# ScalarE's high parts ahead of its exponentials, and unread products on TensorE at the changes of stage

## The edit

Two things are done. In ScalarE's list of an attention, `between(i - 1)` (the copy of a slot and the high part) stands ahead of the exponentials of job i, not behind them. Beside it the sparse layers' order is moved: the second half of the queries becomes the last slot before the attention (the weights are laid out to match) and is no longer waited for before the first scores; the gated convolution's parts are both made in step 8, and the first output slot is taken in step 9 instead of 10; the compressed keys and values are made on VectorE ahead of the maxima of step 5 instead of at the end of that step.

The other thing is `keep_busy`: products of 128 x 512 of a constant tile with itself, into a bank of PSUM that is free, which nobody reads. There are 33 of them in the change to the first sparse layer, 12 in each change to the feed-forward, the second sparse layer and the router (and 4 more in the last), and 16, 14 and 4 in the routing.

```diff
+        BUSY = {2: (22, 11, L_IN[0] + 2), 3: (0, 12, FFN_IN + 2), 4: (0, 12, L_IN[1] + 2), 5: (0, 12, None)}
+        G_ALL = sum(1 for s in g_slots if s % 3 == 2)
...
+            def keep_busy(n, j, free):
+
+                pe.wait_ge(g_free[j], free)
+                steady = small[:, :, :, :, :].rearrange("p k a b c -> p (k a b c)")
+                for _ in range(n):
+                    pe.matmul(g_ps[j][:, :], steady[:, 0:P], steady[:, 0:512], start=True, stop=True, skip_group_check=True)
+
+            def keep_busy_before(n, s):
+
+                keep_busy(n, s % 3, g_nth[s])
...
             def begin(i, first, second=None):
 
                 every, low, high = range(KD), range(4), range(4, KD)
+                early, late, s = BUSY.get(i, (0, 0, None))
+                if early:
+                    keep_busy_before(early, s)
                 for b in range(2):
                     turn_rows_of(i, 0, b)
+                if late and s is not None:
+                    keep_busy_before(late, s)
+                elif late:
+                    keep_busy(late, 2, G_ALL)
...
                     first(0, every)
+                    keep_busy(4, 2, G_ALL)
...
             begin(5, narrow_part(5, HF, NE))
...
+            keep_busy(16, 2, G_ALL)
             pe.wait_ge(upto_in, 16)
             pe.wait_ge(m_on, 1)
...
+            keep_busy(14, 2, G_ALL)
             pe.wait_ge(m_sel, 4)
             pe.wait_ge(m_tlo, NT)
             for q in range(4):
                 gather(q, a_ps[q])
+            keep_busy(4, 2, G_ALL)
...
# ScalarE, attention
+                    if i:
+                        between(i - 1)
                     if i < len(jobs):
                         exps(i, 0)
                     if 2 <= i < len(jobs) + 2:
                         copy_odd(i - 2)
                     if i < len(jobs):
                         exps(i, 1)
-                    if i:
-                        between(i - 1)
...
# the order of the sparse layers
-I_KC, I_Q, I_KS, I_W1, I_U, I_C, I_B = 1, 2, 4, 5, 9, 11, 13
+I_KC, I_Q, I_KS, I_W1, I_U, I_C, I_B = 1, (2, 4), 3, 5, 9, 11, 13
...
-        STEP_ROWS, STEP_GELU, STEP_KV, STEP_TAPS, STEP_PARTS, STEP_OUT = 2, 3, 4, (6, 7), (8, 9), (10, 11)
+        STEP_GELU, STEP_KV, STEP_TAPS, STEP_OUT = 3, 4, (6, 7), (9, 11)
...
-                for s in (s0, s0 + I_Q, s0 + I_Q + 1, s0 + I_KS):
+                for s in (s0, s0 + I_Q[0], s0 + I_KS):
                     pe.wait_ge(g_free[s % 3], g_nth[s] + 1)
...
# ScalarE and VectorE, sparse layers: both gated parts in step 8 (m == I_B + 1), not in steps 8 and 9
+                        if m == I_B + 1:
+                            for j in range(2):
...
# VectorE, attention
+                    if i in before:
+                        before[i]()
                     if i < len(jobs):
                         largest(i, jobs[i])
...
-                attention(pairs_sparse(l), A_L[l], None, between)
+                attention(pairs_sparse(l), A_L[l], None, between, {STEP_KV + 1: keys_and_values})
```

More of the change, by code:

```diff
@@ L947, in _ @@
                 begin(2 + 2 * l, token_part(2 + 2 * l, s0), gates_part(2 + 2 * l, l))
-                for s in (s0 + I_KC, s0 + I_Q):
+                for s in (s0 + I_KC, s0 + I_Q[0]):
                     rows_slot(s)
                 fold_rows(l)
-                for s in (s0 + I_Q + 1, s0 + I_KS):
+                for s in (s0 + I_KS, s0 + I_Q[1]):
                     rows_slot(s)
@@ L997, in between @@
                     if i == STEP_GELU:
+                        s = s0 + I_Q[1]
+                        pe.wait_ge(g_free[s % 3], g_nth[s] + 1)
                         turn_rows()
@@ L1323, in _ @@
                 act.activation(xs[:, :, 0, :], xc_all, ACT.Copy).then_inc(xc_hi_done, 1)
-                copy_slot(s0 + I_Q, sq[:, 0:2, :])
+                copy_slot(s0 + I_Q[0], sq[:, 0:2, :])
                 act.wait_ge(rows_folded, l + 1)
@@ L1327, in _ @@
                                ACT.Sigmoid).then_inc(gates_done, 1)
-                copy_slot(s0 + I_Q + 1, sq[:, 2:4, :])
                 s = s0 + I_KS
@@ L1337, in _ @@
                 ahead(s)
+                copy_slot(s0 + I_Q[1], sq[:, 2:4, :])
                 def gelus():
@@ L1364, in between @@
                             continue
+                        if m == I_B + 1:
+                            for j in range(2):
+                                act.wait_ge(g_free[(s0 + I_B + j) % 3], g_nth[s0 + I_B + j] + 1)
+                                act.activation(y_hi[:, 4 + 2 * j:6 + 2 * j, :],
+                                               part[:, j, :].rearrange("p (a b) -> p a b", a=2), ACT.Copy).then_inc(c_hi, 1)
                         if m == I_W1 + 3:
@@ L1368, in between @@
                         ahead(s0 + m)
[L1369 to L1374, removed]
                 def group_copy(g):
@@ L1709, in select, with attention @@
                         dve.tensor_scalar(sel[:, t, e, :], iota, r, None, ALU.is_equal).then_inc(m_sel, 1)
-            def attention(jobs, a0, group_out, between):
+            def attention(jobs, a0, group_out, between, before={}):
                 most, total = tiny[:, 0:16], tiny[:, 16:32]
@@ L1954, in _ @@
                 dve.tensor_tensor(xs[:, :, 1, :], xc_all, xs[:, :, 0, :].bitcast(F32), ALU.subtract).then_inc(xc_split, 1)
-                for m in range(I_Q, I_W1):
+                for m in range(I_Q[0], I_W1):
                     ahead(s0 + m)
@@ L1996, in between @@
                             gated_taps(s, ps, 2 * (m - I_B))
-                        ahead(s)
[L1998 to L2009, removed]
+                        if m == I_B + 1:
+                            for j in range(2):
+                                dve.wait_ge(c_hi, 2 * l + j + 1)
+                                dve.tensor_tensor(y_lo[:, 4 + 2 * j:6 + 2 * j, :],
+                                                  part[:, j, :].rearrange("p (a b) -> p a b", a=2),
+                                                  y_hi[:, 4 + 2 * j:6 + 2 * j, :].bitcast(F32), ALU.subtract).then_inc(c_lo, 1)
@@ L2010, in between, with keys_and_values @@
+                        ahead(s)
                     if i in STEP_TAPS:
                         taps(2 * STEP_TAPS.index(i))
[L2012 to L2016, removed]
+                def keys_and_values():
+                    j, _ = kv_turn(l)
+                    dve.wait_ge(kv_full, l + 1)
+                    dve.tensor_scalar(kc2[:, :], g_ps[j][:, 0:30], vec[:, V_B2K + l:V_B2K + l + 1], None,
+                                      ALU.add).then_inc(kc_done, 1)
+                    for h in range(4):
+                        rows = slice(32 * h, 32 * h + 32)
+                        ins = dve.tensor_tensor(
+                            vcb[rows, :, h // 2, HD * (h % 2):HD * (h % 2) + HD],
+                            g_ps[j][rows, 128:256].rearrange("p (a b) -> p a b", a=2),
+                            vec[rows, V_B2V + 64 * l:V_B2V + 64 * (l + 1)].unsqueeze(1).to_broadcast([32, 2, HD]), ALU.add)
+                    ins.then_inc(g_free[j], 1)
@@ L2200, in lay_out @@
         small.append(gt)
-        w.append(in_slots(np.concatenate([vs, vw, kc, vc, q, ks, kw], 1)))
+        w.append(in_slots(np.concatenate([vs, vw, kc, vc, q[:, :256], ks, kw, q[:, 256:]], 1)))
         for kind in range(2):
```

## The computation

```python
x = first_block(x, ...)              # even_layer, odd_layer, rms_norm
h = layer_norm(x, ln_in_g, ln_in_b)
for l in range(DEPTH):               # DEPTH = 2
    # hybrid_mixer: z = h @ w_in -> q, kc, vc, ks, vs, kw, vw, gates, u, bg, cg
    #   kc_c, vc_c = compress(kc), compress(vc)      (two products with a gelu between)
    #   o_attn = g0 * cmp_attention + g1 * sel_attention + g2 * win_attention
    #   o_conv = bg * conv(cg * u);  return concat(o_attn, o_conv) @ w_o
    m = hybrid_mixer(h, w_in[l], ...)
    h = layer_norm(ALPHA * h + m, ln1_g[l], ln1_b[l])
    f = swiglu(h, ...) if l % 2 == 0 else moe_swiglu(h, moe_router, ...)
    h = layer_norm(ALPHA * h + f, ln2_g[l], ln2_b[l])
```

## Baseline

| | us |
|---|---|
| median of 3 executions (1506.56 to 1507.90) | 1506.97 |
| the profiled execution, its own time | 1507.06 |
| its span in the trace | 1504.9 |
| TensorE products, busy (92% of the span) | 1382.6 |
| VectorE busy (65%) | 981.1 |
| ScalarE busy (50%) | 756.0 |
| GpSimd busy (7%) | 99.8 |

### Profiler output for the unedited kernel

How to read it: one execution, slowest core, us unless ns; L and a number is a source line. 1 busy time by engine, 2 the same in 40 slices (tenths; PEclk the granted TensorE clock), 3 DMA queues, 4 the chain that set the end, 5 groups by cost and what they waited for, 6 DMA issues and landing times.

```text
span 1504.9 us, 22452 instructions
## 1 busy us (share of the span) xinstructions
PE 1382.6 (92%) x9010; PEld 1230.8 (82%) x9010; DVE 981.1 (65%) x1354; ACT 756.0 (50%) x913; POOL 99.8 (7%) x112
## 2 busy tenths in 40 slices
PE   5999999999999887788999998698799999999995
PEld 5998988789988786678999887686688788888884
DVE  5446456565765566466544466566688889898887
ACT  3455467334323246433433326642377677677672
POOL 0000022100002110000222010001100000000000
PEclk9999999999999989899999999898699999999998
DMA  6543433446533543224654544413398998998995
GB/s 246 182 165 131 149 114 113 168 154 215 192 140 115 207 168 141 98 106 150 214 184 180 196 159 162 159 61 119 142 360 321 349 338 309 354 340 339 329 336 224
DMA packets 43673, 305.82 MB, mean 203 GB/s; under 512 B 4864, under 2 KB 5120, under 8 KB 7744
## 3 DMA queue, kind: packets, MB, share of 16 engines
q1 hardware_dynamic: 41328, 295.69, 53.3%
q0 software_dynamic: 2256, 8.88, 1.7%
HBM read 303.51 MB, written 1.05 MB: 202 GB/s over the span
## 4 chain that ended last, share of the span: by engine, by line
PE 68%; DVE 11%; ACT 9%; issue 6%; DMA 4%; POOL 1%; DVEq 0%; POOLq 0%; SPq 0%; ACTq 0%
PE g_ps L555 16%; PE g_ps L557 15%; PE g_ps L556 15%; ACT w_hi L1164 5%; PE a_ps L555 4%; DMA raw<-w_dram 4%; PE a_ps L557 4%; PE a_ps L556 4%; PE a_ps L560 4%; DVE w_lo L1486 3%; PE a_ps L564 2%; PE o_ps L560 2%; ACT prob L1196 2%; DVE tiny L1533 1%; DVE x L1617 1%
## 5 line engine op out<-in xcount | busy, mean ns | idle before, releaser
L1486 DVE TENSOR_TENSOR w_lo<-raw,w_hi 128x2048 fp32r<-128x2048 f32 x240 | 549.1, 2292 | 298.2 <-ACT w_hi L1164 292.2
L1164 ACT ACTIVATE w_hi<-raw 128x2048 fp32r<-128x2048 f32 x240 | 459.3, 1914 | 228.0 <-PE a_ps L557 78.9
L555 PE MATMUL g_ps<-w_hi,x_hi 128*128 128x256 f32 (+1 forms) x720 | 246.9, 343 | 17.9 <-DVE x_lo L1583 13.0
L555 PE MATMUL g_ps<-x_hi,w_hi 128*128 128x256 f32 x880 | 252.9, 287 | 0.0
L556 PE MATMUL g_ps<-x_lo,w_hi 128*128 128x256 f32 x880 | 250.0, 284 | 0.0
L557 PE MATMUL g_ps<-x_hi,w_lo 128*128 128x256 f32 x880 | 249.9, 284 | 0.0
L557 PE MATMUL g_ps<-w_hi,x_lo 128*128 128x256 f32 (+1 forms) x720 | 241.5, 335 | 0.0
L556 PE MATMUL g_ps<-w_lo,x_hi 128*128 128x256 f32 (+1 forms) x720 | 241.0, 335 | 0.0
L555 PEld LDWEIGHTS g_ps<-x_hi,w_hi 128*128 128x128 f32 x880 | 170.0, 193 | 4.6 <-issue 4.3
L556 PEld LDWEIGHTS g_ps<-x_lo,w_hi 128*128 128x128 f32 x880 | 170.0, 193 | 0.0
L557 PEld LDWEIGHTS g_ps<-x_hi,w_lo 128*128 128x128 f32 x880 | 169.8, 193 | 0.0
(11 more groups left out here) (285 smaller groups left out, 1994.5 us busy)
## 6 DMA issues: line engine op xcount, KB each, us to landing
raw<-w_dram SPq DMA_DIRECT2D x279, 1024.0 KB, 4.9
arena<-rows_dram POOLq DMA_DIRECT2D x3, 1024.0 KB, 5.7
x<-x_dram SPq DMA_DIRECT2D x2, 512.0 KB, 6.9
extra<-extra_dram POOLq DMA_DIRECT2D x1, 1024.0 KB, 5.5
extra<-rows_dram POOLq DMA_DIRECT2D x2, 512.0 KB, 4.1
y_spare<-rows_dram POOLq DMA_DIRECT2D x4, 256.0 KB, 4.6
out_dram<-x SPq DMA_DIRECT2D x2, 512.0 KB, 2.7
extra<-gains_dram SPq DMA_DIRECT2D x1, 512.0 KB, 4.7
```

Of the source, the lines that this page charges most:

```text
L555: pe.matmul(ps, lh, rh, start=start, stop=False, skip_group_check=True)
L1164: act.activation(w_hi[w_place(s)][:, :], raw[PLACE[s]][:, :], ACT.Copy).then_inc(hi_done, 1)
L1486: dve.tensor_tensor(w_lo[w_place(s)][:, :], raw[PLACE[s]][:, :], w_hi[w_place(s)][:, :].bitcast(F32), ALU.subtract).then_inc(lo_done, 1)
```

## On the chip

The kernel now needs 3.9% less time.

The kernel with the change takes 1447.53 us (median of 4 executions, 1447.21 to 1451.49) against 1507.43 us for the kernel before on the same chip: a ratio of 0.9606, 95% interval [0.9586, 0.9626], 59.9 us less.

A forecast was written before the change was run, and what follows sets the result against it. TensorE was taken to set the pace in most stages, a ring of ScalarE and VectorE waits in the later attentions. 4 + 22 + 4 + 10 - 5 = 35 us less, so 1472 us, range 1450 to 1494.

The forecast's parts named there:

- the tails: End of each sparse layer's attention stage: gated parts made one step earlier should give 2 us in each, 4 us.
- The ring: Later layers' attentions: exponentials, ScalarE's high part, VectorE's low part and next maxima wait in a circle; opening it gives 4 + 22 us.
- I take half: Sparse layers' first five attention steps: VectorE and ScalarE need about 5 us a step, so 11 us a layer, 22 both.
- a ceiling of 21 us a layer: Sparse layers' first five attention steps: 53.3 us less TensorE's estimated 32 us, so at most 21 us can go.
- the prediction's 32 us for TensorE: TensorE's share of the sparse layers' first five steps, scaled from 8.40 us, with two full slots and four of a third.
- a ring of 8.86 us against TensorE's 8.40 us: First attention's later steps: opening the ring saves about 0.5 us in each of eight steps, 4 us.
- 10 us back from the clock: Stage changes and routing: unread products bring full clock, halving work done at 0.50; 10 us together.
- 2 us at each of two stage changes: Two changes of stage: full clock from the unread products would save about 2 us at each.
- 6 in the routing: Routing, where the clock was 0.50 with TensorE 4.34 of 5 us busy: full clock would save 6 us.
- 5 us for delays: Unread products may delay real ones, as at the feed-forward's change, already at full clock; 5 us taken off for all.

## Looking back

### Why the time fell by more than the prediction's 35 us

**The main cause.** Two moves in the lists of ScalarE and VectorE gave about 48 of the 59.9 us. With only those two put into the kernel before, it took 1458.25 us instead of 1505.57. ScalarE's high part ahead of its exponentials gave 30.3 us alone; the compressed keys and values ahead of VectorE's maxima of step 5 gave 19.7 us alone. The 107 unread products gave 7 to 9 us on top (1456.05 us without them, 1447.53 us with them) and 5.3 us alone; in the profiled executions the stages in which they stand gave 5.6 us on top and 7.9 alone, while the even layer, which has none of them, moved by 3 us the one way and the other. A few us of the 59.9 are put down to none of these. Of the 25 us by which the forecast of 35 us fell short, 10 lie in the attentions of the sparse layers, 4.6 in the first attention and 4.5 in the tails, each told below.

**The ring, rightly named.** The prediction said that in the later attentions VectorE's low part waits for ScalarE's high part, ScalarE's next exponentials wait for VectorE's next maxima, and the maxima stand behind the low part. VectorE's instructions of the kernel before show it, in order of time (start, length, and in brackets the idle time before and its releaser):

```profile
585.16 1.01 DVE L1767 TENSOR_SCALAR prob<-prob,stat 128x128 f32<-128x128 f32 x4
588.90 2.29 DVE L1486 TENSOR_TENSOR w_lo<-raw,w_hi 128x2048 fp32r<-128x2048 f32 x1 [2.73 <-ACT w_hi L1164]
591.11 0.28 DVE L1746 CUSTOM_DVE_ANT_0 prob<-a_ps,const 128x128 f32<-128x128 f32 x1
```

VectorE idles 2.73 us for the high part, makes the low part, and only then takes the maxima of job 3, whose scores TensorE had made at 584.89. ScalarE's wait for the maxima, from 576 to 620 us (us in total, times, longest):

```profile
ACT prob L1196 <- DVE stat L1746: 10.5, 5, 2.9
```

In the kernel after, the low parts ahead of the maxima of jobs 2 and 3 have no idle time before them:

```profile
566.42 2.28 DVE L1511 TENSOR_TENSOR w_lo<-raw,w_hi 128x2048 fp32r<-128x2048 f32 x1
571.07 2.28 DVE L1511 TENSOR_TENSOR w_lo<-raw,w_hi 128x2048 fp32r<-128x2048 f32 x1
```

From 576 to 620 us before, VectorE waited 15.9 us in five pieces for high parts; in the same steps after (563 to 600 us) it was 4.7 us in two, and no wait of ScalarE for maxima is listed. With ScalarE's list put back into the kernel after, 28 us are lost again. The copy of a slot out of PSUM moved together with the high part, and no run moves one without the other; what ended VectorE's idle time was the high part.

**The step that failed: "I take half".** For the sparse layers the prediction set a ceiling of 21 us a layer, the time of the attention's first steps less TensorE's share, and took only half of it, 11 us, because VectorE and ScalarE need about 5 us a step themselves. The runs show no such loss. From the scores of job 1 (the second pair of heads) to those of job 6 the first layer took 35.8 us instead of 52.9 and the second 38.1 instead of 53.4: 17.1 and 15.3 us less, not 11, with no wait of TensorE left in the stretch. The 5 us themselves were about right (VectorE's maxima of jobs 2 and 3 begin at 568.63 and 573.27, 4.64 us apart with no idle time between), but TensorE's own steps from job 2 on are 5.4 to 9.9 us long, so the other two engines do not hold them up. Job 1's step is shorter, 2.9 us, and went by without a wait; that parts of the weights made four slots ahead carry it is argued, not shown. The limit does show one step earlier, where TensorE waits 3.4 us (6.1 in the second layer) for the maxima of job 0.

The ceiling was too high as well. The five steps that were timed hold three full slots and three of a third of the products, not two and four. A full slot's 48 products, 0.12 us apart, take 5.8 us, so with the right slots the prediction's 32 us for TensorE become 35.8 us, an estimate that meets the time measured, and the ceiling 17.5 us, nearly all of which came in the first layer.

**The wait that was not seen.** The prediction took all of the attention's slack for the ring. TensorE's own waits in the trace before had one of 9.0 us in the first sparse layer and of 8.6 in the second, for VectorE's keys and values. Moving those alone cut it to 1.2 us and took 19.7 us off the kernel. The Trainium skill (Perfetto Trace Analysis, section Optimization Strategy) advises to find the gaps on the engine that one optimizes and the semaphore behind each; here that list had the second cause in its first line.

**The first attention: right mechanism, half the size.** The prediction had a ring of 8.86 us against TensorE's 8.40 us in each of eight steps, 4 us. It was 8.6 us (98.1 to 89.5 us from the first scores of its second half to the low part of its last gated output), and with ScalarE's list alone changed the stretch took 89.5 us too. What was mis-sized is both steps: TensorE's first ones are 6.80, 6.80 and 7.41 us, in both kernels, and only then 8.40, while ScalarE's high parts before came every 9.2 us in the mean. So ScalarE and VectorE fell behind, and TensorE paid most of it in one step of 13.22 us (scores at 222.16 and 235.38): it waited 3.4 us for VectorE's copy of the outputs (L1846) and then ran at a clock of 0.50 (from 228 to 230 us). Its waits there before, none of which is left after:

```profile
PE o_ps L560 <- DVE arena L1846: 7.0, 4, 3.4
```

**The tails: the direction right, the cause mostly another.** They gave 4.3 and 4.2 us (from job 8's scores to the next norm's root, 39.3 to 35.1 and 39.2 to 35.1 us) where the prediction expected 2 each from the gated parts one step earlier. With only the two list moves, and gated parts and output slots as before, the tails already took 36.6 and 35.2 us, so 1.5 and 0.1 us are left for the term that the prediction named.

**The products: the sum near, by errors that offset one another.** The prediction had 10 us back from the clock (2 us at each of two stage changes, 6 in the routing) less 5 us for delays, 5 us net; it was 7 to 9 by the medians and ratios, and 5.6 where the products stand. At the first sparse layer they gave 3.8 us (138.7 us without, 134.9 with), not 2: that change is at full clock after, and so is the attention's start, which is 1.5 of the 3.8. At the second they gave 3.0 us alone (161.0 to 158.0) but nothing on top of the other moves (138.8 without, 139.7 with): job 0's scores came 40.7 us after the stage's start instead of 43.3, but TensorE then waited 6.1 us instead of 3.4 for the maxima, which stood behind the next weights. The chain of the kernel after shows it:

```profile
871.42 4.84 DMA raw<-w_dram
876.29 1.93 ACT w_hi L1190
878.24 2.30 DVE w_lo L1511
880.56 7.63 DMA raw<-w_dram
888.21 1.92 ACT w_hi L1190
```

The load that landed after 7.63 us (4.9 is the median) held the next high part. In the routing 6 us were expected; from before to after 2.9 came, and 1.3 and 2.0 between kernels that differ in the products alone: the gathers' 32 products went from 6.80 to 4.11 us, and the rest of that stage is a chain of small VectorE operations, 5.7 us from the second step of the ranking to the end of the table's clearing in both kernels. The delays did not show: the feed-forward's stage, with 12 products at a clock that was 1.00 already, took 193.6 us after and 194.2 before.

**The clock within the attentions** was a consequence. Before, it fell to 0.50 there; with the two moves and no unread products it was at 1.00 in the later steps, and with the products but without the moves it fell as before. Without the products it dipped once, at the start of the first sparse attention, which cost 1.5 us. The Trainium skill (TensorE: Matmul & The Clock Gate, section What's actually happening) says that the clock has two states, half when TensorE has been idle and full when it has been busy. The trace agrees for the long wait: with the products alone added, the 5 us window without any product went to 0.63, and the next had 0.50. In the router it agrees only in part: there the clock fell while the profile shows TensorE busy (last section).

### What to carry to other kernels

Before sizing a gain from the chain that ended last, list what the pacing engine itself waited for in that stretch: two waits behind one another look like one slow ring, and each can be taken away alone. Where engines run fixed lists in order and buffers are several steps deep, put what releases another engine ahead of what only needs that engine's next result, and take the pacing engine's own time, with the steps and slots counted in the trace, as the bound rather than half the way to it. In this kernel unread products paid only where real work at half clock stood on the path behind the wait.

### What the runs showed of the hardware that was not expected

In the router the products did not keep the clock. The windows of the kernel after there:

```profile
990.00:995.00 5.00, 4.74 (x33) 3.86 (x31) 4.93 (x6) 1.66 (x2) 2.90 (x2) 0.99 0.01 3
995.00:1000.00 5.00, 3.21 (x14) 2.58 (x13) 3.56 (x9) 2.13 (x3) 0.00 (x0) 0.50 0.00 0
1000.00:1005.00 5.00, 5.00 (x23) 4.90 (x23) 4.81 (x5) 1.81 (x2) 3.11 (x1) 0.50 0.00 0
1005.00:1010.00 5.00, 5.00 (x17) 3.88 (x16) 4.30 (x19) 0.20 (x1) 2.11 (x2) 0.64 0.37 119
```

TensorE shows 4.74 of 5 us busy, mostly with the router's products of 8 columns, and then the clock is at 0.50 for the second half of the router, as it was before the change. It came back to 1.00 during the 16 unread products of 512 columns that follow. A busy TensorE in the profile was therefore no sign that the clock would stay.
